# Full-array padded products in place of half-array tiles, and a low part moved from VectorE to GpSimd

**Profile.** The page is one execution under the profiler, slowest core; times in us unless marked ns, Lnnn a source line. Parts: engine busy times, 40 slices in busy tenths (PEclk is TensorE's granted clock), DMA queues, the critical chain, the costliest instruction groups (busy, mean ns, idle before and its releaser), DMA issues.

```text
span 990.6 us, 13176 instructions
## 1 busy us (share of the span) xinstructions
PE 983.1 (99%) x4816; PEld 814.8 (82%) x4816; DVE 652.9 (66%) x808; ACT 422.9 (43%) x868; POOL 667.2 (67%) x529
## 2 busy tenths in 40 slices
PE   9999999999999999999999999999999999999998
PEld 7898888878888888888888888888888888888887
DVE  5596345569843696958757485866748577674485
ACT  5542155467622665525243342524334352433440
POOL 0164466626784328978868777877877787887792
PEclk9999999999999999999999999999999999999999
DMA  8634435541321002121121121122112112112213
GB/s 294 211 85 81 110 79 138 138 164 33 108 65 32 22 22 85 54 64 43 43 86 44 43 73 55 43 60 68 43 43 85 43 43 80 48 42 62 78 58 134
DMA packets 103592, 76.87 MB, mean 78 GB/s; under 512 B 30696, under 2 KB 83944, under 8 KB 103528
## 3 DMA queue, kind: packets, MB, share of 16 engines
q1 hardware_dynamic: 102168, 75.00, 25.2%
q10 hardware_dynamic: 1360, 1.02, 0.4%
HBM read 68.15 MB, written 7.36 MB: 76 GB/s over the span
## 4 chain that ended last, share of the span: by engine, by line
PE 90%; DVE 3%; DMA 2%; ACT 1%; SPq 1%; issue 1%; POOL 0%; ACTq 0%; DVEq 0%
PE banks L878 29%; PE banks L880 28%; PE banks L879 28%; DMA x_in<-in_x 1%; PE banks L1065 1%; PE banks L891 1%; PE banks L968 1%; ACT prob L1582 1%; PE banks L1040 1%; PE banks L980 0%; DMA rstd_b<-rstd_rows 0%; PE banks L1027 0%; DMA rstd_rows<-rpadT 0%; PE banks L990 0%; PE banks L953 0%
## 5 line engine op out<-in xcount | busy, mean ns | idle before, releaser
L808 POOL TENSOR_TENSOR wr_lo<-wr_raw,wr_hi 128x512 fp32r<-128x512 f32 x231 | 319.0, 1412 | 27.1 <-ACT wr_hi L1394 21.9
L802 POOL TENSOR_TENSOR wr_raw<-wr_raw,wr_raw 128x512 f32<-128x512 f32 x132 | 193.6, 1471 | 132.3 <-PE banks L880 72.7
L878 PE MATMUL banks<-hf_hi,wr_hi 128*128 128x512 f32 x616 | 240.2, 390 | 0.0
L879 PE MATMUL banks<-hf_lo,wr_hi 128*128 128x512 f32 x616 | 239.8, 389 | 0.0
L880 PE MATMUL banks<-hf_hi,wr_lo 128*128 128x512 f32 x616 | 239.8, 389 | 0.0
L1394 ACT ACTIVATE wr_hi<-wr_raw 128x512 fp32r<-128x512 f32 x231 | 136.6, 625 | 165.0 <-POOL wr_raw L802 106.0
L2246 DVE TENSOR_TENSOR x<-banks,x 128x1024 f32<-128x1024 f32 x138 | 168.8, 1225 | 51.5 <-PE banks L880 35.2
L878 PE MATMUL banks<-w_hi,actT_hi 128*128 128x512 f32 (+1 forms) x384 | 147.1, 383 | 0.9 <-POOL w_lo L739 0.8
L880 PE MATMUL banks<-w_hi,actT_lo 128*128 128x512 f32 (+1 forms) x384 | 143.3, 373 | 0.0
L879 PE MATMUL banks<-w_lo,actT_hi 128*128 128x512 f32 (+1 forms) x384 | 143.0, 372 | 0.0
L878 PEld LDWEIGHTS banks<-hf_hi,wr_hi 128*128 128x128 f32 x616 | 115.7, 188 | 24.4 <-issue 0.4
(11 more groups left out here) (206 smaller groups left out, 1201.5 us busy)
## 6 DMA issues: line engine op xcount, KB each, us to landing
wr_raw<-in_w_up SPq DMA_DIRECT2D x46, 256.0 KB, 3.2
wr_raw<-in_w_gate SPq DMA_DIRECT2D x44, 256.0 KB, 3.4
wr_raw<-in_w_down SPq DMA_DIRECT2D x44, 256.0 KB, 3.1
w_raw<-in_w_in SPq DMA_DIRECT2D x32, 256.0 KB, 3.6
x_in<-in_x SPq DMA_DIRECT2D x4, 1024.0 KB, 13.1
w_raw<-in_w_out SPq DMA_DIRECT2D x16, 256.0 KB, 2.7
x<-in_x SPq DMA_DIRECT2D x8, 512.0 KB, 6.1
out<-x SPq DMA_DIRECT2D x16, 256.0 KB, 2.1
```

The source lines that it names most:

```text
L802: nc.gpsimd.tensor_tensor(wr_raw[slot(q, f)][:, :], wr_raw[slot(q, a)][:, :], wr_raw[slot(q, b)][:, :], ALU.subtract).then_inc(wsum, 1)
L808: nc.gpsimd.tensor_tensor(wr_lo[s][:, :], wr_raw[s][:, :], wr_hi[s][:, :].bitcast(F32), ALU.subtract).then_inc(wf_lo, 1)
L878: nc.tensor.matmul(ps, x_hi, wh, start=first, stop=False, skip_group_check=more)
L879: nc.tensor.matmul(ps, x_hi, wl, start=False, stop=False, skip_group_check=more)
```

**Old kernel.**

| | before |
|---|---|
| time, median of 3 runs | 992.05 us |
| the profiled execution's own time | 992.37 us |
| its span | 990.6 us |
| mean granted TensorE clock | 1.0 |
| PE busy | 983.1 us (99%), 4816 matmul instructions |
| DVE busy | 652.9 us (66%) |
| ACT busy | 422.9 us (43%) |
| POOL busy | 667.2 us (67%) |
| chain that ended last, share of PE | 90% |

**Task.**

```python
def sliding_window_attention(q, k, v, sinks, slopes):
    ...
    scores = jnp.einsum('bcqkgd,bcskd->bckgqs', qc, kb).astype(jnp.float32) * (ATT_HEAD_DIM ** -0.5)
    ...
    probs = jax.nn.softmax(jnp.concatenate([scores, sink], axis=-1), axis=-1)[..., :-1]
    out = jnp.einsum('bckgqs,bcskd->bcqkgd', probs.astype(vb.dtype), vb)

def mlstm_chunkwise(q, k, v, i_pre, f_pre):
    ...
    c_chunk = jnp.einsum('bhcs,bhcsd,bhcsv->bhcdv', wgt, kc, vc)
    n_chunk = jnp.einsum('bhcs,bhcsd->bhcd', wgt, kc)
    ...
    sc = jnp.einsum('bhcjd,bhcsd->bhcjs', qc, kc) * jnp.exp(d - m_j[..., None])
    inter = jnp.exp(e - m_j)
    num = inter[..., None] * jnp.einsum('bhcjd,bhcdv->bhcjv', qc, c_st) + jnp.einsum('bhcjs,bhcsv->bhcjv', sc, vc)
    den = inter * jnp.einsum('bhcjd,bhcd->bhcj', qc, n_st) + jnp.sum(sc, axis=-1)
    h = num / jnp.maximum(jnp.abs(den), jnp.exp(-m_j))[..., None]
...
        mix = jnp.concatenate([rms_norm(att, g_attn_out[l]), rms_norm(mh, g_mlstm_out[l])], axis=-1)
        x = x + mix @ w_out[l]
        h2 = rms_norm(x, g_ffn[l])
        x = x + (jax.nn.silu(h2 @ w_gate[l]) * (h2 @ w_up[l])) @ w_down[l]
```

**Patch.** The recurrent scores multiply the keys of a pair of heads at once with zero-padded queries (`qz`, which VectorE fills for every tile); states and updates take a pair of heads in one product of 258 columns, over a state that keeps zeros (states) or over whose off-diagonal blocks nobody reads (updates). The attention scores and values multiply with keys and values padded with zeros. VectorE writes the pads, updates the state in four pieces instead of two, and no longer makes the low parts of the recurrent heads' outputs, which GpSimd now does. The first four blocks of rows of w_out are loaded in another order to fit the values' new layout.

```diff
@@ def mlstm_scores
-                for h in range(MH):
-                    rows = slice((h % 2) * DK, (h % 2 + 1) * DK)
-                    last = nc.tensor.matmul(bank[4 + h % 2][:, (h // 2) * P:(h // 2 + 1) * P],
-                                            qkT[rows, 2 + h // 2, a], qkT[rows, h // 2, a], start=True, stop=True)
+                pe.wait_ge(qz_ready, t + 1)
+                for pair in range(MH // 2):
+                    last = nc.tensor.matmul(bank[4 + pair][:, 0:2 * P], qkT[:, 2 + pair, a],
+                                            qz[:, pair, :, :].rearrange("p i n -> p (i n)"), start=True, stop=True)
@@ def mlstm_states
-                    for i in range(2):
-                        rows = slice(i * DK, (i + 1) * DK)
-                        last = nc.tensor.matmul(bank[6 + i][:, value_region(pair)], qi[rows, pair, :],
-                                                cst[rows, pair, :], start=False, stop=pair == 1,
-                                                skip_group_check=True)
+                    last = nc.tensor.matmul(bank[6 + pair][:, 0:2 * (DV + 1)], qi[:, pair, :],
+                                            cst[pair][:, :], start=False, stop=True,
+                                            skip_group_check=True)
@@ def mlstm_updates
-                for h in range(MH):
-                    rows = slice((h % 2) * DK, (h % 2 + 1) * DK)
-                    last = nc.tensor.matmul(bank[3][rows, (h // 2) * (DV + 1):(h // 2 + 1) * (DV + 1)],
-                                            kw[t % 2][:, h, :], mvx[:, t, h, :], start=True, stop=True)
+                for pair in range(MH // 2):
+                    heads = slice(2 * pair, 2 * pair + 2)
+                    last = nc.tensor.matmul(bank[2 + pair][:, 0:2 * (DV + 1)],
+                                            kw[t % 2][:, heads, :].rearrange("p h d -> p (h d)"),
+                                            mvx[:, t, heads, :].rearrange("p h d -> p (h d)"), start=True, stop=True)
@@ def att_scores
-                for c2 in range(2):
+                for c2, done in ((0, s_c0), (1, s_c1)):
                     start = t * P + c2 * CHUNK
                     for b in range(2):
-                        o = (c2 * 2 + b) * P
-                        for kv, done in ((0, s_kv0), (1, s_kv1)):
-                            rows = slice(kv * HD, (kv + 1) * HD)
-                            last = nc.tensor.matmul(bank[4 + kv][:, o:o + P], q[rows, 2 * b + c2, :],
-                                                    kT[rows, start:start + P], start=True, stop=True)
-                            if (c2, b) == (1, 1):
-                                last.then_inc(done, 1)
+                        o = bank[4 + c2][:, :].rearrange("p (v m n) -> p m v n", v=KV, m=2)[:, b]
+                        last = nc.tensor.matmul(o, q[:, 2 * b + c2, :], kTz[:, :, start:start + P],
+                                                start=b == 0, stop=b == 1, skip_group_check=True)
+                    last.then_inc(done, 1)
@@ def att_values
+                o = bank[2][:, :].rearrange("p (e c n) -> p c e n", e=4, c=2)
                 for c2 in range(2):
                     for kv in range(KV):
-                        ...
-                        for i2 in range(2):
-                            rows = slice(i2 * HD, (i2 + 1) * HD)
-                            b0 = kv * 4 + c2 * 2
-                            rhs = pT[t % 2][:, b0:b0 + 2, i2 * CHUNK:(i2 + 1) * CHUNK]
-                            o = bank[2][rows, kv * 2 * P:(kv + 1) * 2 * P].rearrange("p (b n) -> p b n", b=2)
-                            last = nc.tensor.matmul(o[:, :, c2 * CHUNK:(c2 + 1) * CHUNK], v, rhs,
-                                                    start=True, stop=True)
+                        b0 = kv * 4 + c2 * 2
+                        rhs = pT[t % 2][:, b0:b0 + 2, :].rearrange("p b n -> p (b n)")
+                        last = nc.tensor.matmul(o[:, c2], vz[c2][:, t, kv * HD:kv * HD + P], rhs,
+                                                start=kv == 0 and c2 == 0, stop=kv == 1 and c2 == 1,
+                                                skip_group_check=True)
@@ gpsimd
+            def head_low(t):
+                pool.wait_ge(mh_back, 16 * (t + 1))
+                pool.wait_ge(mixb_hi, t + 1)
+                a = slice(t % 4 * P, (t % 4 + 1) * P)
+                nc.gpsimd.tensor_tensor(actT_lo[:, t // 4, 4:8, a],
+                                        mh[:, t, :].rearrange("p (k n) -> p k n", k=4),
+                                        actT_hi[:, t // 4, 4:8, a].bitcast(F32),
+                                        ALU.subtract).then_inc(mixb_ready, 1)
@@ vector
+            def padded_queries(t):
+                if t >= 1:
+                    dve.wait_ge(sc_done, t)
+                a = slice(t * P, (t + 1) * P)
+                for i in range(2):
+                    rows = slice(i * DK, (i + 1) * DK)
+                    ins = V_.tensor_copy(qz[rows, :, i, :], qkT[rows, 0:2, a])
+                    if i == 0:
+                        step(ins)
+                ins.then_inc(qz_ready, 1)
...
-                        step(V_.scalar_tensor_tensor(cst[:, 0, :], cst[:, 0, :], aold2[:, tt, 0:1],
-                                                     bank[3][:, 0:DV + 1], ALU.mult, ALU.add))
-                        V_.scalar_tensor_tensor(cst[:, 1, :], cst[:, 1, :], aold2[:, tt, 1:2],
-                                                bank[3][:, DV + 1:2 * (DV + 1)], ALU.mult,
-                                                ALU.add).then_inc(c_ready, 1)
+                        for h in range(MH):
+                            rows = slice((h % 2) * DK, (h % 2 + 1) * DK)
+                            c = value_columns(h % 2)
+                            ins = V_.scalar_tensor_tensor(cst[h // 2][rows, c], cst[h // 2][rows, c],
+                                                          aold2[rows, tt, h // 2:h // 2 + 1], bank[2 + h // 2][rows, c],
+                                                          ALU.mult, ALU.add)
...
-                if 0 <= s - 1 < T:
-                    ...
-                    V_.tensor_tensor(actT_lo[:, tt // 4, 4:8, a],
-                                     mh[:, tt, :].rearrange("p (k n) -> p k n", k=4),
-                                     actT_hi[:, tt // 4, 4:8, a].bitcast(F32),
-                                     ALU.subtract).then_inc(mixb_ready, 1)
+                if s == 0:
+                    dve.wait_ge(sc_done, T)
+                    dve.wait_ge(num_done, T)
+                    step(V_.memset(kT1[0:HD, :], 0.0))
+                    link(V_.tensor_copy(kT1[HD:P, :], kT0[HD:P, :]))
+                    step(V_.memset(kT0[HD:P, :], 0.0))
+                    step(V_.memset(v_prev[:, :, HD:2 * HD], 0.0))
+                    step(V_.memset(v_cur[:, :, HD:2 * HD], 0.0))
+                    dve.wait_ge(dve_step, steps[0])
+                    V_.memset(v_prev[0:CHUNK, 0, :], 0.0).then_inc(v_zero, 1)
```

More of the change, by code:

```diff
@@ L104, in hymba_block @@
     w_out_k = w_out.rearrange("a (k p) n -> k p (a n)", p=P)
+    w_out_h = w_out.rearrange("a (h d) n -> h d (a n)", d=HD)
     w_gate_k = w_gate.rearrange("a (k p) n -> p (a k) n", p=P)
@@ L146, in hymba_block @@
         nm_b = [nm_b0, nm_b1]
+        bias, _ = place("bias", [P, 2, N], at=base[0] - 4 * D)
         stat, _ = place("stat", [P, T])
@@ L161, in hymba_block @@
         aold2, _ = place("aold2", [P, T, 2])
-        den4, _ = place("den4", [P, MH])
         nsink, _ = place("nsink", [P, 8])
@@ L171, in hymba_block @@
         krs, _ = place("krs", [P, 2 * T])
+        den4, _ = place("den4", [P, MH], at=base[0] - 128)
         J = base[0]
@@ L191, in hymba_block @@
         qi, e = place("qi", [P, 2, P], at=e)
-        cst, e = place("cst", [P, 2, DV + 1], at=e)
+        cst0, e = place("cst0", [P, 2 * (DV + 1)], at=e)
         kturn0, _ = place("kturn0", [P, S], at=mwork)
@@ L209, in hymba_block @@
         kvs, e = place("kvs", [P, T, NKV], at=V)
-        v_prev, e = place("v_prev", [P, T, KV * HD], at=e)
-        w1_raw, _ = place("w1_raw", [P, K, NKV], at=V + 4 * T * NKV)
-        kT, v_end = place("kT", [P, CHUNK + S], at=e)
+        pT0, pe_ = place("pT0", [P, 8, P], at=V)
+        pT1, pe_ = place("pT1", [P, 8, P], at=pe_)
+        assert pe_ <= e
+        w1_raw, _ = place("w1_raw", [P, K, NKV], at=e)
+        kTz, v_end = place("kTz", [P, KV, CHUNK + S], at=e)
+        kT0, kT1 = kTz[:, 0, :], kTz[:, 1, :]
+        qz, e = place("qz", [P, 2, 2, P], at=v_end - 4 * (CHUNK + S))
+        cst1, e = place("cst1", [P, 2 * (DV + 1)], at=e)
+        cst = [cst0, cst1]
+        assert e <= v_end
         h2buf0, e = place("h2buf0", [P, D], at=V)
@@ L231, in hymba_block @@
         msq, _ = place("msq", [P, MH * DV], BF16, at=e)
-        bias, e = place("bias", [P, 2, N], at=E)
-        qT0, e = place("qT0", [P, 4, P], at=e)
+        qT0, e = place("qT0", [P, 4, P], at=E)
```

(141 more changed lines are left out.)

**Effect.** New time over old: 1.0196, so slower.

The changed kernel takes 1011.33 us (median of 4 runs, 1011.3 to 1011.96) against 992.05 us before: a ratio of 1.0196, with a 95% interval of 1.0178 to 1.0213. It is slower by 19.3 us.

What follows compares the result with a forecast made beforehand. The prediction took TensorE to bound both stages: about 6 us more in the recurrent and 10.5 us in the attention stage, together about 16 us over 992.05 us, gave 1007.5 us, range 999 to 1012, with 0.87 for slower.

Steps and rivals of the forecast that it cites:

- TensorE bounds both stages, so the cost of the small products counts in full: Recurrent and attention tiles: TensorE is busy 99% of the span and small products follow each other without a gap.
- Full-array float32 costs 1.72 ns a column, also for wide products: Padded products: scores become 0.88 us, states and updates 0.89 us, attention scores and values 1.76 us each.
- The rival: Float32 passes: weight load bounds 128 columns, so 256 cost the same 0.11 us; time 984 us, chance 0.10 for faster.
- Half-array products run side by side: Small products of both stages: two half-array products overlap, recurrent scores taking 0.45 us for 512 columns; padding gives that up.
- Without changes of shape some 0.2 us come back a recurrent tile: First projection matmul behind the recurrent products, 0.43 us: may get some 0.2 us back as the tile shape stays.
- The products cost 16 us in sum: Both stages: 0.77 us over some 7.5 recurrent tiles, 6 us, and 1.3 over 8 attention tiles, 10.5 us.
- VectorE's pads and copies mostly hide, with at most a microsecond at the first attention tile: VectorE, busy 66%: some microseconds of extra work mostly fit; a first attention tile waiting for pads could add a microsecond.
- GpSimd's extra subtraction fits, since the engine is busy 67%: GpSimd: one extra subtraction a tile should mostly fit; taking it off VectorE gains nothing while TensorE is the limit.

**Why the prediction was right, and where its terms were off.**

The main cause of the slowdown is that the padded products take away an overlap. Two products that each use half of the array's rows or columns ran side by side, so 512 columns of recurrent scores took 0.45 us on TensorE; the padded form streams the same 512 columns one after another through the whole array and takes 0.86. With everything else of the change in place but the two side effects named below, swapping only the products (and the banks they land in) between the padded and the half-array form moved the time from 993.18 to 1004.34 us: 11.2 of the 19.3 us. The forecast was 1007.5 us (999 to 1012) and slower; the time is 1011.33.

- *TensorE bounds both stages, so the cost of the small products counts in full.* Right for nearly all tiles: a recurrent tile became 0.73 us longer, an attention tile about 1.1, with TensorE without gaps in both. It failed at the first attention tiles, where TensorE had waited 1.6 us once before the change and the longer products filled that wait.
- *Full-array float32 costs 1.72 ns a column, also for wide products.* Right within 2%: 516 columns took 0.87 us and 1024 took 1.73. The rival, that a wider product would cost no more than a narrow one because the weight load bounds it (984 us), is out: an instruction of 258 columns took 0.218 us (0.87 / 4), one of 129 columns 0.111 (0.89 / 8).
- *Half-array products run side by side.* Right, and shown by order: with the same unpadded products issued one half after the other, the kernel before took 999.37 us, and attention scores went from 1.09 to 1.64 us. The Trainium skill, TensorEngine Tiling (Array Packing), section Theoretical Speedup, states up to 2x for a dimension of at most 64; the traces agree with a little less, 0.86 to 0.45 us (1.9x) for recurrent scores and 1.73 to 1.09 (1.6x) for attention scores, where eight pairs of instructions at 0.111 us would take 0.89; the changes of shape around them may be the rest, which was not tried apart.
- *Without changes of shape some 0.2 us come back a recurrent tile.* Right: the three products became 0.91 us longer in the chain (1.69 to 2.60), the tile 0.73, so 0.18 came back; the first projection matmul behind them went from 0.43 to 0.23 us. The price of one change is seen where eight identical full-array instructions took 0.98 us when a half-array product followed and 0.89 when a full-array one did: 0.09 us. The same page of the Trainium skill, section Key Properties, says that a change of tiling mode drains the engine; the trace agrees, with this 0.09 us.
- *The products cost 16 us in sum.* Mis-sized: 11.2 us. Between the two kernels that differ in the products alone, the recurrent stage was 4.6 us longer (6 in the forecast) and the attention stage 6.7 (10.5 in the forecast). The tile costs were a little high (0.77 and 1.3 us where 0.73 and 1.1 were measured), the step from the first recurrent tile to the second grew by 0.3 us only, and 1.6 us of the loss fell into a wait of TensorE for the first attention tile, which the longer products filled.
- *VectorE's pads and copies mostly hide, with at most a microsecond at the first attention tile.* Right: with only the pads, copies, the four-piece update and the moved values left of the change, the kernel took 993.18 us, 1.1 us over before (0.1 to 2.0 by the interval).
- *GpSimd's extra subtraction fits, since the engine is busy 67%.* This step failed. With the subtraction back on VectorE the changed kernel took 1008.22 us, 3.1 us less. Busy share did not tell it: the instruction is short (1.3 us) but waits up to 9.9 us for ScalarE at the head of an in-order queue, and the weight splits behind it hold up SyncE's load of the score penalties, so the first score additions start at 214.16 us; with the subtraction on VectorE they start at 211.00 and wait for no load.
- *Not foreseen at all:* taking a 16-byte buffer out of its place moved all later buffers by 32 bytes. With 32 unused bytes put back, the changed kernel took 1007.49 us, 3.8 us less, 3.7 of it in the last stage, whose products the change does not touch. Of some 2750 matmuls there, 597 started 229 ns or more after the one before in the changed kernel, and 16 with the 32 bytes; the others were 226.7 ns apart in both.

So the direction and the main mechanism held, and the closeness of the sum is partly luck: one term was 5 us too large and 7 us of side effects were missing. The account is 11.2 + 3.8 + 3.1 + 1.1 = 19.2 of 19.3 us. It closes because each part is a step from one measured kernel to the next; the independent check in it is that the two side effects, taken away one at a time, add to 6.95 us and together were 6.99. Taken away in another order the products are 10.0 us and the side effects 8.1.

**What to carry to other kernels.**

Before half-array products are padded to the full array, compare columns per microsecond: where neighbours on the two halves already overlap, padding doubles the streamed time and saves only a small cost per change of shape. Alternate the halves in program order. A short instruction moved to another engine brings its wait along and stops everything behind it in that queue, and a changed list of small buffers can move the big ones: keep the addresses of untouched buffers the same when a change is measured.

**What the hardware showed that was not expected.**

- The two halves need not alternate strictly. In groups of two products a half, done one after the other, states and updates cost what they did when alternating (0.65 and 0.59 to 0.60 us); in groups of four the attention scores cost 1.64 instead of 1.09 us. In the trace a product of the second half starts while three instructions of the first half that stand ahead of it have yet to start.
- The place of the buffers in SBUF changed the pace of float32r matmuls of 512 columns. With part of the large buffers at an odd multiple of 32 bytes a stage of 628.5 us took 632.2 us; a gap of 32 bytes alone brought it back to 628.5. The loss sits in one matmul of five (597 of some 2750 start 229 ns or more after the one before, against 16 with the gap), while the others keep 226.7 ns. Which buffers matter, the matmuls' own operands or those of other engines, was not tried.
